# Depthwise convolution of a Conformer trunk: five pairs of taps on TensorE instead of six for the first seven channel tiles

**Profile.** How to read it: one execution, slowest core, us unless ns; L and a number is a source line. 1 busy time by engine, 2 the same in 40 slices (tenths; PEclk the granted TensorE clock), 3 DMA queues, 4 the chain that set the end, 5 groups by cost and what they waited for, 6 DMA issues and landing times.

```text
span 2761.5 us, 37212 instructions
## 1 busy us (share of the span) xinstructions
PE 2650.4 (96%) x13941; PEld 2177.3 (79%) x13941; DVE 1524.8 (55%) x2112; ACT 1164.8 (42%) x2247; POOL 1217.5 (44%) x931
## 2 busy tenths in 40 slices
PE   8999869889999999999999999997999999999996
PEld 7878758778888888888888754686888888888885
DVE  3598884765555565336640177456655556532543
ACT  3334553144444444334421288303444444443442
POOL 3212202344444444457743166425544444445775
PEclk9999989999999999999999999998999999999998
DMA  4001003122222223746532000421222222265563
GB/s 142 29 19 30 31 1 130 76 64 67 75 66 71 67 71 98 245 141 196 184 116 47 1 1 1 138 75 63 75 75 65 71 68 71 66 220 171 176 203 122
DMA packets 215295, 250.33 MB, mean 91 GB/s; under 512 B 34369, under 2 KB 153273, under 8 KB 215128
## 3 DMA queue, kind: packets, MB, share of 16 engines
q1 hardware_dynamic: 193736, 171.16, 20.9%
q10 hardware_dynamic: 21392, 76.95, 7.3%
HBM read 198.91 MB, written 49.15 MB: 90 GB/s over the span
## 4 chain that ended last, share of the span: by engine, by line
PE 86%; DVE 6%; ACT 3%; issue 2%; POOL 2%; DMA 1%; POOLq 0%; DVEq 0%; ACTq 0%; SPq 0%
PE bank L803 25%; PE bank L806 25%; PE bank L808 25%; PE bank L902 3%; PE bank L1269 2%; PE bank L1285 2%; PE bank L1297 2%; DVE y L1924 2%; POOL w_lo L718 1%; ACT y L1473 1%; PE bank L833 1%; PE bank L848 1%; DVE y L1853 0%; DVE y L1848 0%; DVE stats L1834 0%
## 5 line engine op out<-in xcount | busy, mean ns | idle before, releaser
L718 POOL TENSOR_TENSOR w_lo<-raw_pieces,w_hi 128x512 fp32r<-128x512 f32 x564 | 787.9, 1407 | 737.2 <-ACT w_hi L1511 736.4
L1511 ACT ACTIVATE w_hi<-raw_pieces 128x512 fp32r<-128x512 f32 x564 | 351.3, 628 | 492.8 <-PE bank L803 414.5
L2124 DVE TENSOR_TENSOR h_lo<-h_raw,h_hi 128x384 fp32r<-128x384 f32 (+1 forms) x118 | 150.3, 1273 | 300.4 <-ACT h_hi L1537 300.4
L803 PE MATMUL bank<-w_hi,h_hi 128*128 128x512 f32 x776 | 303.1, 391 | 1.5 <-DVE y L2133 1.5
L808 PE MATMUL bank<-w_hi,h_lo 128*128 128x512 f32 x776 | 302.0, 389 | 0.0
L806 PE MATMUL bank<-w_lo,h_hi 128*128 128x512 f32 x776 | 302.0, 389 | 0.0
L672 POOL CAST w_hi<-raw_pieces 128x512 fp32r<-128x512 f32 x88 | 61.7, 701 | 490.9 <-PE bank L803 475.6
L803 PE MATMUL bank<-s_hi,w_hi 128*128 128x512 f32 x680 | 268.0, 394 | 4.1 <-ACT gate_rows L1561 4.1
L806 PE MATMUL bank<-s_lo,w_hi 128*128 128x512 f32 x680 | 265.7, 391 | 0.0
L808 PE MATMUL bank<-s_hi,w_lo 128*128 128x512 f32 x680 | 265.4, 390 | 0.0
L803 PE MATMUL bank<-a_hi,w_hi 128*128 128x512 f32 x528 | 211.6, 401 | 18.0 <-POOL w_lo L718 15.0
(11 more groups left out here) (216 smaller groups left out, 5603.6 us busy)
## 6 DMA issues: line engine op xcount, KB each, us to landing
raw_pieces<-in_ffn_w_down_dram SPq DMA_DIRECT2D x252, 256.0 KB, 3.1
raw_pieces<-in_ffn_w_up_dram SPq DMA_DIRECT2D x168, 256.0 KB, 2.8
h_dram<-up_out ACTq DMA_DIRECT2D x42, 640.0 KB, 2.9
h_raw<-h_dram SPq DMA_DIRECT2D x84, 192.0 KB, 3.2
residual_dram<-y ACTq DMA_DIRECT2D x30, 512.0 KB, 2.6
y<-residual_dram ACTq DMA_DIRECT2D x30, 512.0 KB, 10.9
raw_pieces<-in_conv_w_pw_dram SPq DMA_DIRECT2D x48, 256.0 KB, 2.7
h_raw<-h_dram SPq DMA_DIRECT2D x34, 256.0 KB, 3.4
```

The lines of the kernel that those rows point to most:

```text
L718: pool.tensor_tensor(WL[:, ring(p), :], source, WH[:, ring(p), :].bitcast(F32), ALU.subtract).then_inc(piece_split, 1)
L803: mm = pe.matmul(out, left[0], right[0], start=first, stop=False, skip_group_check=more)
L1511: act.activation(WH[:, ring(base + p), :], source, ACT.Copy).then_inc(piece_hi, 1)
L2124: dve.tensor_tensor(out, landed_raw[0:rows, 0:n], hi[0:rows, 0:n].bitcast(F32), ALU.subtract).then_inc(h_low, 1)
```

**Timings so far.**

| quantity | before |
|---|---|
| time, median of 3 runs | 2762.91 us (2762.13 to 2764.24) |
| the profiled execution's own time | 2763.39 us |
| span of that execution in the trace | 2761.5 us |
| TensorE products, busy | 2650.4 us, 96% of the span |
| VectorE, busy | 1524.8 us, 55% |
| ScalarE, busy | 1164.8 us, 42% |
| VectorE's taps (L1924), 266 instructions | 215.6 us busy |
| TensorE's taps (L902), share of the chain that ended last | 3% of the span |
| TensorE's taps waiting for VectorE's low part of glu, from 60 to 345 us | 5.9 us in 6 waits |

**Computes.**

```python
def conformer_conv(x, w_pw1, b_pw1, w_dw, b_dw, g_n, b_n, w_pw2, b_pw2):
    h = x @ w_pw1 + b_pw1
    a, gate = jnp.split(h, 2, axis=-1)
    h = a * jax.nn.sigmoid(gate)
    h = depthwise_conv(h, w_dw, b_dw)          # 31 taps along the tokens, one filter per channel
    h = jax.nn.silu(layer_norm(h, g_n, b_n))
    return h @ w_pw2 + b_pw2
```

**Change tried.** One constant goes from 6 to 5. It gives the number of tap pairs that TensorE takes in the first seven channel tiles, and with it the number of diagonals that ScalarE builds for each of them (20 activations instead of 24) and the number of taps left to VectorE (21 instead of 19). The third chunk of TensorE's taps becomes 276 columns wide instead of 278. The last tile keeps its 16 pairs.

```diff
-    TAP_PAIRS = 6
+    TAP_PAIRS = 5
     LAST_PAIRS = 16
...
         V_TAPS = TAPS - 2 * TAP_PAIRS
```

**Predicted.** The prediction took the loop shared by TensorE and VectorE as the bound, with VectorE becoming the limit. Its terms, -1.9 - 4.5 + 0.2 - 1.4 + 3.2 = -4.4 us, gave 2758.7 us, range 2754.5 to 2763.5.

**After the run.** Change in run time: +0.51%.

The kernel after takes 2776.35 us (median of 5 runs, 2774.81 to 2779.02) against 2762.4 us before in the same comparison: a ratio of 1.0051, with a 95% interval of 1.0036 to 1.0066. The change makes the kernel about 14 us slower. The span of the profiled execution grew from 2761.5 to 2774.8 us.

What follows compares the result with a forecast made beforehand.

Steps and rivals of the forecast that it cites:

- TensorE would gain 1.9 us a tile: In the convolution loop, taking a sixth of the tap products off TensorE saves about 1.9 us a tile, all on the loop.
- two taps on VectorE cost 3.2 or 3.4 us a tile: In the convolution loop, VectorE's added taps cost two fifteenths of 23.96 or of 25.35 us per tile.
- that uses up VectorE's waits: In the loop, the added taps fill VectorE's waits, so VectorE becomes the limit; turns change by 1.5 us less or 0.1 more.
- one kind of turn: Loop turns where VectorE waits 3.43 us for moved columns plus 1.26 for a sigmoid; three such turns save 4.5 us.
- the last stretch: At the loop's end, TensorE's two shorter chunks save 1.4 us, but VectorE's taps of the seventh tile grow by 3.2.
- The way to the other side: In the loop, added taps fully lengthen every turn: +9 us, 2772 us; slower by over 0.2% had chance 0.06.

**Why the prediction was wrong.**

**The main cause of the 14 us.** A turn is one pass of the loop over the channel tiles, from one tile's long row of VectorE taps to the next. In each turn GpSimd splits four pieces of the next tile's weights into a high part (a cast) and a low part (a subtraction). Before, most of that fell into VectorE's waits. After, it runs beside VectorE's additions of the moved columns and the first four taps of a tile (eight instructions), and the instructions of both engines get longer: a tap took 2.31 us instead of 1.27, a cast 1.61 instead of 0.61. With the splits against it VectorE's convolution work needs 42.6 us a turn, and the turn before took about 40.6. With the same five pairs and 21 taps, but GpSimd splitting 64 instead of 512 columns of the projection's later weight pieces, the turn fell from 42.9 to 38.7 us and the kernel took 2761.12 us instead of 2776.35. In that same run the one turn in which GpSimd still split whole pieces took 42.6 us.

**That TensorE would gain 1.9 us a tile: near in size, but gained in the first turn alone.** An undisturbed chunk of TensorE's taps fell from 4.37 to 3.68 us, twice, and the short one from 2.56 to 2.20, 1.7 us together. The first turn, in which VectorE still had slack, got 1.7 us shorter. With two taps left out on VectorE, so that TensorE's saving stood almost alone, the five other turns still took 40.3 to 40.7 us and the kernel 2759.88 us against 2763.08, about 3 us for all.

**That two taps on VectorE cost 3.2 or 3.4 us a tile: right at 3.2.** The long run of taps grew from 23.96 to 27.14 us where it had been undisturbed, and the seventh tile's taps, alone on the chain, from 30.33 to 33.51 us. The 3.4 was a share of a run of 25.35 us that GpSimd had already stretched; that run grew by 1.8 us only. With those two taps left out the kernel took 2759.88 us instead of 2776.35.

**The step that failed: "that uses up VectorE's waits", at the price of the taps alone.** The prediction subtracted 3.2 us from waits of 4.7 us in one kind of turn, and 3.4 from 3.25 us in the other, as if these were empty. On VectorE they were; but GpSimd did its four splits of the next tile's weights in them, about 1.9 us each when undisturbed. Once VectorE was late, the splits ran beside its additions and its first taps: the eight tap instructions went from 6.45 to 9.2 us and the sample's addition from 0.41 to 1.5, as measured where VectorE hardly waited at all. That is 2.8 + 1.1 us and 0.2 in the other addition, about 4.1 us on a clean turn (one whose splits were small) of 38.6 to 38.7: the 42.6 measured. The rest of the step held: VectorE did become the limit. With the splits small it waited for the moved columns 0.2 us at most in a clean turn, and these turns took 38.6 to 38.7 us, where the prediction had 39.2 and about 40.3.

**A smaller term that failed: the last stretch.** From the last turn to the end of the seventh tile's taps the prediction let TensorE's two shorter chunks save 1.4 us against 3.2 us of added taps. The stretch grew by 3.5 us, from 67.5 to 71.0. TensorE's first chunk there took 5.11 us at a granted clock of 0.77; with two taps left out on VectorE it took 3.76 at 1.00, and the stretch was 1.4 us shorter than before. With TensorE's idle time filled by products, the chunk took 3.76 us too, but VectorE's addition in this stretch 2.29 us instead of 1.21, and the stretch was still 70.7 us.

**The rows before already held the sign.** The addition for the prompt took 1.83 us in one turn and 1.45 in another, though 1.22 by itself; the long run of 30 tap instructions took 23.96 us in one and 25.35 in the next. The prediction took these as two kinds of turns, each with a price of its own, instead of asking who made the same instruction longer.

**The way to the other side was named, but with another mechanism.** It said the added taps would lengthen each turn in full because VectorE's waits for the moved columns turn up again, 2772 us. After the change some of these waits did stay, 1.3 to 2.6 us in four of the five turns; but when TensorE's clock was kept up they were gone altogether and the turn still took 42.6 us.

**What the lower clock cost.** After the change TensorE idled 3.0 to 3.6 us before a tile's first taps and then ran, in the 6.5 us behind, at a granted clock of 0.54 once and of 0.74 to 0.77 four times (in part at 1.2 GHz instead of 2.4); its first chunk took 5.1 to 6.45 us instead of 3.68. It looks like the main cause and is a small part: with the idle time filled by 13 products the clock stayed at 1.00, the five turns took 212.7 us together instead of 214.75 (202.9 before), and the kernel took 2775.12 us, 1.2 us less, with runs that overlap. VectorE was at its limit right behind.

**What stays open.** A GpSimd cast that met the long run of taps mostly stood still until that run ended, 4.1 to 6.8 us after the change. In two turns of the kernel before it came through among the same taps in 0.70 and 0.86 us, and from there the two engines took turns, as they did beside the additions and first taps. Why it is one or the other was not tried, nor whether the splits could be placed where they block nothing that counts.

**What to carry to other kernels.**

An engine's wait is only slack if no other engine needs it. Before VectorE is given work to fill its waits, look at what GpSimd runs in them: where both have operands in SBUF, as here, the work pushed out of the gap can lengthen the instructions of both. And when the same instruction shows two durations in one trace, look for the engine that was busy beside the longer one before using a mean.

**What the runs showed of the hardware.**

- VectorE's instructions with two inputs in SBUF and GpSimd's casts and subtractions delay each other by most of the other's instruction: a tap of 1.27 us took 2.31 beside a subtraction that takes 1.29 alone, a cast of 0.61 took 1.61, and 5.27 beside an unbroken run of taps. The Trainium skill, "SBUF — State Buffer", section "SBUF: two separate sides", speaks of an exclusive lock for the whole instruction; these durations come near it.
- The gated product, which has only one of its two tensor inputs in SBUF and the other in a bank, delayed nobody: GpSimd's splits beside it took 0.62 and 1.29 us, as alone.
- Even a tiny cast was held up: with 64 columns, 0.24 us undisturbed, the first one of a burst took 6.13 us beside VectorE's taps.
- TensorE kept its granted clock over waits of 0.5 to 1.3 us (1.00 in each turn before). After five waits of 3.0 to 3.6 us it had 0.54 once and 0.74 to 0.77 four times in the 6.5 us behind. After three waits of 2.5 us, with five pairs and two taps left out on VectorE, it had 0.73, 0.72 and 1.00 in the 6 us behind.
